# A decoder block on eight cores: a second home for half of the heads' sums, one more full home for weight loads, and a load queue in the order of use

## The chip, the cores and the metric

The kernel runs on the 8 cores of one Trainium2 chip. Each core computes 64 of the 512 output tokens, all from its own copy of the inputs; the cores exchange nothing. The time is that of the slowest core in device microseconds, the median of several executions.

## The reference

`x` is (1, 512, 1024) float32; 16 meta tokens are put in front. All arithmetic is float32. Cut to what matters:

```
h = h + 0.5 * swiglu(rmsnorm(h, norm_ffn1), gate1, up1, down1)      # d_ff = 2816
u = rmsnorm(h, norm_mix)
gq, gk, gv, gr, glr, dq, dk, dv, iq, ik, iw, ga, gb = split(u @ w_in)
y_a = gla_mixer(gq, gk, gv, gr, glr, ...)         # 4 heads, gated linear attention, silu(gr)
y_b = dsa_mixer(dq, dk, dv, iq, ik, iw, rel_bias) # 8 heads, softmax over the top 128 keys of an indexer
merged = sigmoid(ga) * (y_a @ w_up_a) + sigmoid(gb) * (y_b @ w_up_b)
h = h + merged @ w_out
h = h + 0.5 * swiglu(rmsnorm(h, norm_ffn2), gate2, up2, down2)
out = rmsnorm(h, norm_final)[:, 16:]
```

## The kernel before

**Stages.** A core takes a window of 528 tokens that ends with its own 64. FFN1 and the projections that need all tokens (the shared key of the indexer, the gates, the keys of gated linear attention) run over the whole window, feature-major, with each weight tile split into a high and a low part (L753, up to about 457 us). What follows concerns the core's own 64 tokens: the own products of `u` with iq, gq, dq, gr, ga, gb (`own_mm`, L790), the key products dq x wk (`key_query`, L933), the transposes of `u` into token-major `utok` (L960), the logits (L1012), the weighted sums of tokens (`weighted`, L1027 and L1031), values, merge, FFN2 and the final norm.

**The heads' sums.** Values are not projected per token. For each head the normalized weights are first multiplied with `u` in token-major form, which gives a 1024-vector per own token and head, and only that is multiplied with dv. `weighted(m, ...)` makes one of 8 groups of 128 features. The groups go first over the 4 heads of the linear attention (into `zTg`, read by `gla_values` with gv0 and gv1), then over half of the 8 attention heads (half 0), then over the other half (half 1). The halves are made of heads 0, 1, 4, 5 and 2, 3, 6, 7 (`pair_heads`). ScalarE copies each group from PSUM into `zT` (L684), which has room for all 8 heads, 16 KB per partition. `values(0)` multiplies half 0 with dv0 and stands behind group (1, 0), that is half 1, m = 0; `values(1)` (dv1) follows the last group.

**Weight loads.** The weights of the own-token stages come as 40 loads of up to 16 KB per partition (2 MB in all; the four f2 loads 1.5 MB, fd5 1 MB), on the one DMA queue of SyncE (SP). `LOADS` gives their order. The names: wk0/wk1 the key weights, gr/ga/gb the gates, gv0/gv1 and dv0/dv1 the values, ua, ub, wo the merge, f0g0 to f2u1 the gate and up weights of FFN2 in three column chunks, fd0 to fd5 its down weights. The first five go into the five homes of the ring in four pieces each while FFN1 runs. Each later one takes the home that was given free first: `BEFORE[n]` is the load that had it, and SP waits for the counter that says that its last reader is done (`ring_free`, or `late_free` for the first load of a late home). SP works in order, so a load that waits for its home holds back all behind it.

Five *late homes* appear in other tensors' space once those are done: `gla` (first used by dv1), `bias` (ub0), `rows` (ub1), `tokens` (f0u1), which comes free with the last of the 24 groups of sums, and `values` (fd5), 8 KB only, over `zTg`, which comes free with gv1. fd5 is half a load and is therefore taken out of the order: it is issued ahead of f0u1 (L399 to L403). The homes of the others: f0g0 waits for ua0, f0g1 for ua1, f0u0 for dv0, f1g0 for dv1, f1g1 and f1u0 for ub0 and ub1, f1u1 and f2g0 for wo0 and wo1, f2g1 to f2u1 for f0g0 to f0u0, fd0 to fd4 for f0u1, f1g0, f1g1, f1u0 and f1u1. At the start: wk1 waits for iq, gr0 for gq, gr1 for dq0, ga0 for dq1, ga1 for wk0, gb0 for wk1.

**TensorE's order around the first part:** dq0, dq1, transposes, gr0, transposes of dq, gr1 (L790), then eight key products with transposes between them, then `utok`, then the logits.

Of the kernel before, what the change touches and what calls it, by code (L numbers as in the profile page):

```python
# [25 lines left out]
ACT = mybir.ActivationFunctionType  # L26
# [3 lines left out]
P = 128  # L30
D = 1024
KT = D // P
# [3 lines left out]
OWN = SEQ // CORES  # L36
# [8 lines left out]
AH, DH = 8, 128  # L45
# [21 lines left out]
PART = BANK // 2  # L67
# [17 lines left out]
for _n in PARTS:  # L85
    for _ft in range(_f, _f + _n):
# [10 lines left out]


FF_CHUNKS = ((0, 512), (512, 512), (1024, 384))
LOADS = (["iq", "gq", "dq0", "dq1", "wk0", "wk1", "gr0", "gr1", "ga0", "ga1", "gb0", "gb1", "gv0", "gv1",  # L100
          "ua0", "ua1", "dv0", "dv1", "ub0", "ub1", "wo0", "wo1"]
         + [f"f{c}{w}{i}" for c in range(len(FF_CHUNKS)) for w in "gu" for i in range(2)]
         + [f"fd{i}" for i in range(6)])
# [2 lines left out]
LOAD = {name: s for s, name in enumerate(LOADS)}  # L106
EARLY = RING
PIECES = 4
EARLY_EVERY, EARLY_FROM = 2, 8

LATE = {"gla": LOAD["dv1"], "bias": LOAD["ub0"], "rows": LOAD["ub1"], "tokens": LOAD["f0u1"],
        "values": LOAD["fd5"]}

SLOT, BEFORE = [], []
for _s in range(len(LOADS)):
# [19 lines left out]
def build(nc, io):  # L135
    ctx = ExitStack()
    with ctx:
# [8 lines left out]
        def region(start, end=arena_bytes):  # L146
            cur = [start]

            def put(name, shape, dt=F32):
                size = int(np.prod(shape[1:])) * (1 if dt == U8 else 4)  # L150
                off = cur[0]
                cur[0] = off + (size + 31) // 32 * 32
                assert cur[0] <= end, (name, cur[0], end)
                return nc.alloc_sbuf_tensor_at(name, shape, dt, offset=base + off)
            put.here = lambda: cur[0]
            return put

        put = region(0)
# [38 lines left out]
        B0 = put.here()  # L197
# [10 lines left out]
        put = region(H0, A0)  # L208
# [3 lines left out]
        put = region(H0, A0)  # L212
# [3 lines left out]
        put = region(A0, B0)  # L216
        utok0 = put("utok0", [P, D], F32R)
        utok = put("utok", [P, len(CHUNKS) - 1, D])
        R1 = put.here()
        zT = put("zT", [P, KT, AH * OWN])  # L220
        G0 = put.here()
        zTg = put("zTg", [P, KT, GH * OWN])
        R2 = put.here()
        X = put("X", [P, NL, GH * OWN])
        ga, gb, gr = (put(n, [P, BANK]) for n in ("ga", "gb", "gr"))
# [6 lines left out]
        put = region(A0, R1)  # L232
# [3 lines left out]
        put = region(A0, R1)  # L236
# [70 lines left out]
        def pair_heads(x, half):  # L307

            return x.rearrange("p (a b n) -> p a b n", a=2, b=2)[:, :, half, :]

        late = {}
        for n, start, end in (("bias", P1, arena_bytes), ("rows", H0, A0), ("gla", C0, P0), ("tokens", A1, R1),
                              ("values", G0, R2)):
            late[n] = region(start, end)(f"late_{n}", [P, min(RCOLS, (end - start) // 4)])

        def ring_at(name):

            s_ = SLOT[LOAD[name]]
            return late[s_][:, :] if s_ in late else ring[:, s_, :]
# [34 lines left out]
        @block.sync  # L354
        def _(sp):
            def stream(g):
                kind = STREAM[g]
                if kind[0] == "down":
                    _, m, k0, n = kind
                    src, cols = io["w_down1"][m][:, k0 * P:(k0 + n) * P], n * P  # L360
                elif kind[0] in ("gate", "up"):
                    src, cols = io["w_up1"][2 * kind[1] + (kind[0] == "up")], KT * P
                else:
                    src, cols = io["w_all"][0 if kind[0] == "misc" else 1 + kind[1]], KT * P
                if g >= RAW:
                    sp.wait_ge(s["w_lo"], g - RAW + 1)
                sp.dma_start(raw[:, g % RAW, 0:cols], src).then_inc(raw_in[g % RAW], 16)

            def own(name, cut=slice(None)):
                n, cols = LOAD[name], load_cols(name)  # L370
                if BEFORE[n] in late_free:
                    sp.wait_ge(*late_free[BEFORE[n]])
                elif BEFORE[n] is not None:
                    sp.wait_ge(*ring_free(LOADS[BEFORE[n]]))
                if name == LOADS[RING - 1]:
                    sp.wait_ge(s["lvl_cast"], 1)
                sp.dma_start(ring_at(name)[:, 0:cols][:, cut], io["w_own"][n][:, 0:cols][:, cut])\
                  .then_inc(ring_in[SLOT[n]], 16)

            stream(0)  # L380
            for n in range(KT // 2):
                sp.dma_start(hT[:, 2 * n:2 * n + 2, :], io["xT"][:, 2 * n:2 * n + 2, :]).then_inc(h_in[n], 16)
                if n == 1:
                    stream(1)
            for g in range(2, RAW):
                stream(g)
            for t, name in ((ident, "ident"), (admit, "admit"), (stack, "stack"), (masks, "lvlmask"), (wlr, "w_lr")):
                dst = t[GLR, :] if name == "w_lr" else t[:, :, :] if name == "lvlmask" else t[:, :]
                sp.dma_start(dst, io[name]).then_inc(s["consts2"], 16)
            for g in range(RAW, G_END):  # L390
                stream(g)
                if g == 4:
                    sp.wait_ge(s["rstd_ok"], 1)
                    sp.dma_start(oneh[:, :], io["oneh"]).then_inc(s["biases"], 16)
                    sp.dma_start(relb[:, :], io["rel_bias"]).then_inc(s["biases"], 16)
                piece, rest = divmod(g - EARLY_FROM, EARLY_EVERY)
                if rest == 0 and 0 <= piece < EARLY * PIECES:
                    n, i = divmod(piece, PIECES)
                    own(LOADS[n], slice(i * RCOLS // PIECES, (i + 1) * RCOLS // PIECES))  # L399
            for name in LOADS[EARLY:-1]:  # L400
                if LOAD[name] == LATE["tokens"]:
                    own(LOADS[-1])
                own(name)  # L403
            for c in range(2):
                sp.wait_ge(s["out_ok"], c + 1)
                sp.dma_start(io["out"][:, c * PART:(c + 1) * PART], outtok[:, c * PART:(c + 1) * PART]).then_inc(s["out_st"], 16)
            sp.wait_ge(s["out_st"], 32)
# [52 lines left out]
        def _(act):  # L460
# [220 lines left out]
            for half in range(2):  # L681
                for m in range(KT):
                    act.wait_ge(s["zt_mm"], (half + 1) * KT + m + 1)
                    act.activation(pair_heads(zT[:, m, :], half), pb[:, m % 2, 0:PART].rearrange("p (a n) -> p a n", a=2),  # L684
                                   ACT.Copy).then_inc(s["zt_ok"], 1)
                    if (half, m) == (0, 3):
                        act.wait_ge(s["yat_mm"], 1)
                        act.activation(halves(yaT[:, :].rearrange("p (k t) -> p k t", t=OWN)), by_token(3), ACT.Copy)\
                           .then_inc(s["yaT_ok"], 1)
                    if (half, m) == (1, 1):  # L690
                        yb_out(0)
# [45 lines left out]
        def _(pe):  # L737
# [331 lines left out]
            def values(c):  # L1069

                name = f"dv{c}"
                pe.wait_ge(*loaded(name))
                for j in range(2):
                    for k in range(KT):
                        if j == 0:
                            pe.wait_ge(s["zt_ok"], (c + 1) * KT + k + 1)
                        for g in range(2):
                            h = 4 * g + 2 * c + j
                            o = j * 2048 + (2 * k + g) * DH
                            mm = pe.matmul(pb[g * OWN:(g + 1) * OWN, YB_BANKS[c], j * DH:(j + 1) * DH],  # L1080
                                           zT[:, k, h * OWN:(h + 1) * OWN], ring_at(name)[:, o:o + DH],
                                           start=k == 0, stop=k == KT - 1)
                mm.then_inc(s["ring_used"], 1)

# [7 lines left out]
            for half in range(2):  # L1092
                for m in range(KT):
                    pe.wait_ge(s["zt_ok"], (half + 1) * KT + m - 1)
                    weighted(m, m % 2, lambda x: pair_heads(x[:, 0:AH * OWN], half),
                             lambda x: x.rearrange("p (a n) -> p a n", a=2))
                    if (half, m) == (0, 1):
                        pe.wait_ge(s["ya_ok"], 2)
                        transposes(3, yatok, 4).then_inc(s["yat_mm"], 1)
                    if (half, m) == (0, 4):  # L1100
                        pe.wait_ge(s["yaT_ok"], 1)
                        own_product(4, ("ua0", "ua1"), lambda k: yaT[:, k * OWN:(k + 1) * OWN], BANK)
                    if (half, m) == (1, 0):
                        values(0)
                    if (half, m) == (1, 5):
                        part_T(6, ybtok, 0, "yb_ev", "ybt_mm")
# [510 lines left out]
```

## Time and profile before

| | |
|---|---|
| time, median of 3 runs | 708.58 us (708.46 to 709.35) |
| profiled execution | 709.27 us; span of its slowest core (6) 707.5 us |
| spans of the cores 0 to 7 | 706.4, 700.4, 701.2, 706.7, 704.2, 699.4, 707.5, 698.7 us |
| TensorE busy (matmul) | 681.8 us, 96% of the span |
| VectorE, ScalarE, GpSimd busy | 272.2, 209.6, 190.8 us |
| HBM read | 122.42 MB, 173 GB/s over the span |

The span runs from the first to the last instruction of a core; the profiled execution's own time is 1.8 us more. A row of the timeline gives the start, the time from the first start to the last end, engine, line, operation, output and inputs, shape and count, and in brackets the idle time of the engine before it and what ended it. A float32 matmul stands in the trace as two instructions. Times are us from the start of the span.

### The profile page before, as it was taken

The numbers are of one execution on the slowest core, as the hardware profiler recorded it, in microseconds if no ns is written. First come the engines' busy times: TensorE is split into PE (matmuls) and PEld (weight loads), VectorE is DVE, ScalarE is ACT, GpSimd is POOL, SyncE is SP. The second block draws the span as 40 slices with busy tenths as digits, with TensorE's granted clock in tenths as the row PEclk, the third lists the DMA queues.
The fourth block names the chain that finished last, engine by engine and source line by source line (L and its number), as shares of the span: only waits on it lengthen the run. The fifth ranks groups of instructions, "written<-read, shape, count | busy, mean of one in ns | idle before, by whom it ended". The sixth has DMA issues, their size and how long they took to land. (4 is left out here: it accounts for less than half of the span.)

```text
span 707.5 us, 11489 instructions; the slowest of 8 cores (698.7 to 707.5 us)
## 1 busy us (share of the span) xinstructions
PE 681.8 (96%) x5079; PEld 583.6 (82%) x5079; DVE 272.2 (38%) x346; ACT 209.6 (30%) x328; POOL 190.8 (27%) x134
## 2 busy tenths in 40 slices
PE   8999999999999999999999989989999999999875
PEld 8999999999999999999999987726667768753343
DVE  3553543463246324632463955592532000011101
ACT  4632322222222222222222722128624321111010
POOL 0144524542544254426442631100260000000000
PEclk9999999999999999999999999999999999999998
DMA  8346636623732144214311423367963799799991
GB/s 233 101 130 170 215 94 184 211 92 115 216 120 65 48 130 124 61 46 138 121 55 46 140 77 144 119 245 251 321 261 109 290 330 331 279 303 322 329 361 52
DMA packets 24505, 123.44 MB, mean 174 GB/s; under 512 B 2864, under 2 KB 5680, under 8 KB 19976
## 3 DMA queue, kind: packets, MB, share of 16 engines
q1 hardware_dynamic: 23488, 121.21, 52.8%
q10 hardware_dynamic: 968, 1.51, 0.6%
q8 instruction: 40, 0.66, 0.4%
q14 instruction: 9, 0.07, 0.0%
HBM read 122.42 MB, written 0.28 MB: 173 GB/s over the span
## 5 line engine op out<-in xcount | busy, mean ns | idle before, releaser
L415 POOL TENSOR_TENSOR wl<-raw,wh 128x1024 fp32r<-128x1024 f32 (+2 forms) x94 | 170.9, 1822 | 263.1 <-ACT wh L468 237.8
L753 PE MATMUL pb<-xh,wh 128*128 128x264 f32 x784 | 161.5, 287 | 5.2 <-DVE xl L1221 4.0
L753 PE MATMUL pb<-xl,wh 128*128 128x264 f32 x784 | 160.7, 286 | 0.0
L753 PE MATMUL pb<-xh,wl 128*128 128x264 f32 x784 | 160.4, 286 | 0.0
L468 ACT ACTIVATE wh<-raw 128x1024 fp32r<-128x1024 f32 (+2 forms) x97 | 80.6, 831 | 258.6 <-PE pb L753 235.6
L753 PEld LDWEIGHTS pb<-xh,wh 128*128 128x128 f32 x784 | 122.5, 189 | 7.2 <-issue 3.1
L753 PEld LDWEIGHTS pb<-xl,wh 128*128 128x128 f32 x784 | 122.2, 189 | 0.0
L753 PEld LDWEIGHTS pb<-xh,wl 128*128 128x128 f32 x784 | 122.2, 190 | 0.0
L753 PE MATMUL pb<-ah,wh 128*128 128x264 f32 x352 | 71.8, 285 | 0.0
L753 PE MATMUL pb<-ah,wl 128*128 128x264 f32 x352 | 71.6, 285 | 0.0
L753 PE MATMUL pb<-al,wh 128*128 128x264 f32 x352 | 71.6, 285 | 0.0
L1290 DVE SCALAR_TENSOR_TENSOR hT<-pb,hT 128x528 f32<-128x528 f32 x48 | 33.6, 706 | 71.7 <-PE pb L753 71.7
L753 PEld LDWEIGHTS pb<-ah,wh 128*128 128x128 f32 x352 | 54.8, 189 | 0.1
L753 PEld LDWEIGHTS pb<-al,wh 128*128 128x128 f32 x352 | 54.6, 188 | 0.0
L753 PEld LDWEIGHTS pb<-ah,wl 128*128 128x128 f32 x352 | 54.5, 188 | 0.0
L1269 DVE TENSOR_TENSOR g<-zg,sg 128x528 f32<-128x528 f32 x22 | 41.4, 1881 | 18.8 <-ACT sg L525 18.8
L1031 PE MATMUL pb<-pT,utok 128*128 128x256 f32 x192 | 44.7, 379 | 0.0
L1278 DVE TENSOR_TENSOR al<-actf,ah 128x528 fp32r<-128x528 f32 x22 | 35.7, 1621 | 19.0 <-ACT ah L529 19.0
L1241 DVE TENSOR_TENSOR zg<-pb,rstd 128x528 f32<-128x528 f32 x22 | 15.6, 707 | 64.0 <-PE pb L753 60.2
L1031 PEld LDWEIGHTS pb<-pT,utok 128*128 128x128 f32 x192 | 34.8, 190 | 4.2
L790 PE MATMUL pb<-ring,u 128*64 128x512 f32 (+1 forms) x176 | 32.5, 519 | 2.2 <-DMA ring<-in_w_own 2.2
L1012 PE MATMUL pb<-u,qkT 128*128 128x264 f32 x128 | 29.6, 388 | 0.0
(265 smaller groups left out, 614.2 us busy)
## 6 DMA issues: line engine op xcount, KB each, us to landing
ring<-in_w_own SPq DMA_DIRECT2D x19, 2048.0 KB, 11.8
raw<-in_w_up SPq DMA_DIRECT2D x44, 512.0 KB, 3.8
ring<-in_w_own SPq DMA_DIRECT2D x20, 512.0 KB, 5.0
raw<-in_w_down SPq DMA_DIRECT2D x32, 256.0 KB, 2.7
late_gla<-in_w_own SPq DMA_DIRECT2D x3, 2048.0 KB, 15.6
late_bias<-in_w_own SPq DMA_DIRECT2D x3, 2048.0 KB, 21.4
late_rows<-in_w_own SPq DMA_DIRECT2D x3, 2048.0 KB, 18.5
ring<-in_w_own SPq DMA_DIRECT2D x4, 1536.0 KB, 23.5
```

Of the source, the lines that this page charges most:

```text
L415: pool.tensor_tensor(wl[:, g % SPLIT, 0:cols], raw[:, g % RAW, 0:cols], f(wh[:, g % SPLIT, 0:cols]), ALU.subtract).then_inc(s["w_lo"], 1)
L468: act.activation(wh[:, g % SPLIT, 0:cols], raw[:, g % RAW, 0:cols], ACT.Copy).then_inc(s["w_hi"], 1)
L753: mm = pe.matmul(pb[:, b + i, 0:HALF], w, x[:, k, i * HALF:(i + 1) * HALF], start=k == 0 and n == 0, stop=k == kts - 1 and n == 2)
L790: mm = pe.matmul(pb[g * OWN:(g + 1) * OWN, bank, 0:n], x(k0 + k), ring_at(name)[:, c:c + n], start=k0 + k == 0, stop=k0 + k == KT - 1)
L1012: mm = pe.matmul(pb[:, 2 * (t % 2) + i, 0:HALF], qkT[:, k, t * P:(t + 1) * P], u[:, k, i * HALF:(i + 1) * HALF], start=k == 0, stop=k == K ...
L1031: mm = pe.matmul(out(pb[:, bank, 0:PART]), utok[0:n, c - 1, m * P:(m + 1) * P], rows(pT[0:n, c - 1, :]), start=False, stop=c == len(CHUNKS ...
L1241: dve.tensor_tensor(two(dst), wide(PAIR[g]), two(rstd[:, :]), ALU.mult).then_inc(s["evac"], 1)
L1269: dve.tensor_tensor(g2[:, :], zg[:, :], sg[:, :], ALU.mult).then_inc(s["gated"], 1)
L1278: dve.tensor_tensor(al[:, k, :], actf[:, :], f(ah[:, k, :]), ALU.subtract).then_inc(s["act_lo"], 1)
L1290: dve.scalar_tensor_tensor(out=two(hT[:, m, :]), in0=wide(PAIR[g]), scalar=0.5, in1=two(hT[:, m, :]), op0=ALU.mult, op1=ALU.add).then_inc( ...
```

## The change

The order of loads brings gr0 and gr1 ahead of wk0 and wk1. `zT` holds the four heads of one half only, 8 KB per partition, and half 1 is written over half 0. Its first two groups (m = 0, 1) would overwrite what `values(0)` still has to read, so they go into `gr`, whose last reader is the normed rows of linear attention (`ya_ok`), and `values(0)` stands behind group (1, 1) instead of (1, 0). The heads stand densely in either half. The 8 KB won lie beside `zTg`, and the late home `values` has now 16 KB, from the same release (gv1); its first load is f0g0. `tokens` starts with f1g0. No load stands out of the order, and fd5 is the last to be issued. So f0g0 waits for gv1, f0g1 for ua0, f0u0 for ua1, f0u1 for dv0, f1g0 for the 24 groups, f1g1 for dv1, f1u0 and f1u1 for ub0 and ub1, f2g0 and f2g1 for wo0 and wo1, f2u0 to fd5 for f0g0, f0g1, f0u0, f0u1, f1g0, f1g1, f1u0 and f1u1. At the start gr1 waits for iq, wk0 for gq, wk1 for dq0, ga1 for gr0, gb0 for gr1.

```diff
-LOADS = (["iq", "gq", "dq0", "dq1", "wk0", "wk1", "gr0", "gr1", "ga0", "ga1", "gb0", "gb1", "gv0", "gv1",
+LOADS = (["iq", "gq", "dq0", "dq1", "gr0", "gr1", "wk0", "wk1", "ga0", "ga1", "gb0", "gb1", "gv0", "gv1",
...
-LATE = {"gla": LOAD["dv1"], "bias": LOAD["ub0"], "rows": LOAD["ub1"], "tokens": LOAD["f0u1"],
-        "values": LOAD["fd5"]}
+LATE = {"gla": LOAD["dv1"], "bias": LOAD["ub0"], "rows": LOAD["ub1"], "tokens": LOAD["f1g0"],
+        "values": LOAD["f0g0"]}
...
-        zT = put("zT", [P, KT, AH * OWN])
-        G0 = put.here()
+        zT = put("zT", [P, KT, PART])
+        Z1 = put.here()
+        G0 = region(Z1 + 4 * KT * PART).here()
+        put = region(G0, B0)
...
+        def zT_of(half, m):
+
+            return gr[:, m * PART:(m + 1) * PART] if half and m < 2 else zT[:, m, :]
...
-                              ("values", G0, R2)):
+                              ("values", Z1, R2)):
...
-            for name in LOADS[EARLY:-1]:
-                if LOAD[name] == LATE["tokens"]:
-                    own(LOADS[-1])
+            for name in LOADS[EARLY:]:
                 own(name)
...
-                    act.activation(pair_heads(zT[:, m, :], half), pb[:, m % 2, 0:PART].rearrange("p (a n) -> p a n", a=2),
-                                   ACT.Copy).then_inc(s["zt_ok"], 1)
+                    if (half, m) == (1, 0):
+                        act.wait_ge(s["ya_ok"], 2)
+                    act.activation(zT_of(half, m), pb[:, m % 2, 0:PART], ACT.Copy).then_inc(s["zt_ok"], 1)
...
-                            h = 4 * g + 2 * c + j
+                            h = 2 * g + j
...
-                                           zT[:, k, h * OWN:(h + 1) * OWN], ring_at(name)[:, o:o + DH],
+                                           zT_of(c, k)[:, h * OWN:(h + 1) * OWN], ring_at(name)[:, o:o + DH],
...
-                    if (half, m) == (1, 0):
+                    if (half, m) == (1, 1):
                         values(0)
```

## Rows read from the trace of the kernel before

**Rows 1.** The page: share of the DMA engines and rate, 40 slices
```profile
DMA  8346636623732144214311423367963799799991
GB/s 233 101 130 170 215 94 184 211 92 115 216 120 65 48 130 124 61 46 138 121 55 46 140 77 144 119 245 251 321 261 109 290 330 331 279 303 322 329 361 52
```

**Rows 2.** Chain of waits from 440 us: start, us, what
```profile
460.51 10.07 DMA ring<-in_w_own
...
658.31 37.15 DMA ring<-in_w_own
...
695.50 6.85 PE pb L1201 x48
```

**Rows 3.** Timeline of TensorE, 425 to 500 us
```profile
464.21 3.65 PE L790 MATMUL pb<-ring,u 128*64 128x512 f32 x16
...
470.63 3.65 PE L790 MATMUL pb<-ring,u 128*64 128x512 f32 x16 [2.18 <-DMA ring<-in_w_own]
...
479.71 1.08 PE L933 MATMUL pb<-ring,dqT 128*64 128x512 f32 x4
```

**Rows 4.** Timeline of the SP queue, four windows of an issue each
```profile
432.82 0.33 SPq L377 DMA_DIRECT2D ring<-in_w_own  x1
...
565.71 0.33 SPq L377 DMA_DIRECT2D ring<-in_w_own  x1
...
594.21 0.43 SPq L377 DMA_DIRECT2D late_values<-in_w_own  x1
...
607.20 0.33 SPq L377 DMA_DIRECT2D late_tokens<-in_w_own  x1
```

**Rows 5.** Stretches: length, busy time by engine, granted clock, DMA share, GB/s
```profile
584.70:605.10 20.40, 20.40 (x148) 18.04 (x146) 0.00 (x0) 3.68 (x10) 0.00 (x0) 1.00 0.92 332
605.10:617.60 12.50, 12.02 (x128) 8.89 (x129) 0.85 (x2) 1.94 (x6) 0.00 (x0) 1.00 0.69 249
617.60:637.00 19.40, 19.40 (x168) 10.74 (x166) 3.21 (x8) 2.11 (x6) 0.00 (x0) 1.00 0.96 312
637.00:658.30 21.30, 21.30 (x102) 7.23 (x100) 2.42 (x4) 3.33 (x5) 0.00 (x0) 1.00 0.98 318
...
695.50:702.40 6.90, 6.82 (x48) 3.96 (x48) 0.45 (x2) 0.43 (x2) 0.00 (x0) 0.79 0.00 0
```

**Rows 6.** Line L377, the load issued at 565.71 (wo1): time to landing
```profile
DMA to landing us min/median/max: 18.9/18.9/18.9
```

**Rows 7.** Line L377, the load issued at 594.21 (fd5): time to landing
```profile
DMA to landing us min/median/max: 10.9/10.9/10.9
```

**Rows 8.** Timeline of VectorE, 455 to 636 us
```profile
480.67 0.43 DVE L1356 TENSOR_SCALAR score<-score 128x528 f32<-128x528 f32 x1
...
512.51 0.71 DVE L1399 TENSOR_TENSOR pr<-pb,strip 128x528 f32<-128x528 f32 x1 [2.88 <-ACT ke L626]
...
568.16 0.88 DVE L1446 SCALAR_TENSOR_TENSOR yatok<-pb,orstd,gr 128x256 f32<-128x256 f32 x2
```

**Rows 9.** Timeline of TensorE, 582 to 707 us
```profile
590.09 3.71 PE L1080 MATMUL pb<-ring,zT 128*64 128x128 f32 x64
...
663.95 5.38 PE L790 MATMUL pb<-ring,x2T 128*64 128x384 f32 x32
671.43 3.67 PE L1201 MATMUL pb<-late_tokens,actT 128*64 128x256 f32 x32 [2.10 <-DMA late_tokens<-in_w_own]
...
678.03 5.29 PE L1201 MATMUL pb<-late_gla,actT 128*64 128x256 f32 x32 [2.45 <-DMA late_gla<-in_w_own]
...
689.11 3.67 PE L1201 MATMUL pb<-late_rows,actT 128*64 128x256 f32 x32 [1.98 <-DMA late_rows<-in_w_own]
695.50 5.09 PE L1201 MATMUL pb<-ring,actT 128*64 128x256 f32 x32 [2.72 <-DMA ring<-in_w_own]
```

**Rows 10.** Timeline of ScalarE, 540 to 636 us: copies of the sums
```profile
588.34 0.38 ACT L684 ACTIVATE zT<-pb 128x256 f32<-128x256 f32 x1 [1.47 <-PE pb L1031]
```

**Rows 11.** Timeline of TensorE on core 0, 456 to 475 us
```profile
470.12 5.35 PE L790 MATMUL pb<-ring,u 128*64 128x512 f32 x16 [2.39 <-DMA ring<-in_w_own]
```

## The prediction

> **What bounds the kernel now.** I read the page first: TensorE is busy nearly everywhere, but in the last slices but one the memory traffic stands at 300 to 360 GB/s, while in earlier ones it falls to half [rows 1]. The chain of waits then says where a load sets the time. In the last 270 us there are two such places: a wait for a weight load that ends at 470.58, and the 37.15 us before 695.46, in which the last load of the kernel is on its way [rows 2]. Behind that load TensorE has 6.85 us of work. Everything else in the chain is TensorE's own work, so a gain has to come from one of the two places, or from the order of TensorE's work.
>
> The first place in TensorE's order of time: the product with gr0 starts at 464.21, and the one with gr1 at 470.63, after 2.18 us of idle time [rows 3]. gr1 was issued only at 460.51, when dq0 gave its home free, and landed 10.07 us later [rows 2].
>
> The second place is a matter of when loads may start. From 658.3 on TensorE only waits and eats: fd0 at 671.43, fd1 at 678.03, fd3 at 689.11, fd4 at 695.50, each after an idle time that a DMA ended, 9.25 us in the four [rows 9]. fd4 landed 37 us after its issue [rows 2]: it queues behind others, so what counts is how many bytes stand ahead of it and where the DMA engines lay idle. They did so before 617.6: from 605.1 to 617.6 their share is 0.69 and the rate 249 GB/s, against 0.92 to 0.98 and 312 to 332 GB/s in the stretches around [rows 5]. The cause is the SP queue: fd5 was issued at 594.21 [rows 4] and landed 10.9 us later, at 605.1 [rows 7], and the next load (f0u1) was issued at 607.20, at the end of the second half's sums [rows 4].
>
> **The change, part by part.**
>
> (1) *gr ahead of wk.* With the new order gr0 has the fifth home and is brought in pieces during FFN1, and gr1 follows iq, whose home came free when the load at 432.8 was issued [rows 4]. It is there 20 us before it is wanted. The 2.18 us of idle time go. Does another wait take its place? wk0 follows gq and goes out 17 us before the old gr1; it is wanted when gr1 is done. wk1 takes the old place of gr1: issued at 460.51, landed at 470.6 [rows 2]. It is wanted by the fifth key product, which began at 479.71 [rows 3] and would begin at 477.5. So 7 us are left. DVE's list of the largest scores ends at 481.1 and is wanted by its first logits, at 512.51 [rows 8]; ACT's and POOL's chains of the gates start at the end of the key products and move along. So the whole 2.18 us reach the stages behind: every release of a home there comes 2.18 us earlier. On core 0 the product behind this wait also ran 1.70 us longer (5.35 instead of 3.65 us) after 2.39 us of idle time [rows 11]; that core, 1.1 us behind core 6 in its span, gains 4.1 us here, so core 6 stays the one to count with. Term: -2.2 us. Below: 0, if a wait for wk0 or wk1 replaces it; above: -4.1.
>
> (2) *The second half's sums written densely, two of them into gr; values(0) one group later.* ACT's 16 copies keep their size, 128x256, 0.38 us each [rows 10]. TensorE's matmuls are the same in number and shape; values(0), 3.71 us [rows 9], and the group of sums behind it change places, and the sum of the two stays. The copy of its result goes out after the copy of group (1, 1) in either order, and its reader comes 7 us later. A group takes 1.9 us by the spacing of the copies (0.38 us and the 1.47 us of idle time that ends with the next sums [rows 10]), so the home of dv0 comes free 1.85 us later, and f0u1 now waits for it: at 593.80 + 1.85 - 2.18 = 593.5, long before its turn on the DMA engines. Term: 0; without that cover it would be 1.85 us. gr itself was last read for the normed rows, until 569.04 [rows 8], so the copies into it wait for nothing.
>
> (3) *A full home from gv1's release on.* wo1 was issued at 565.71 by the same release [rows 4] and landed 18.9 us later, at 584.6 [rows 6]. f0g0 now stands right behind it instead of waiting for ua0; the queue never empties there. What matters is that f0g1, f0u0 and f0u1 move up too, so that the four loads f0g0 to f0u1 are all issued by 593.5. Between 584.6 and 605.1 three loads and a half landed (f0g0, f0g1, f0u0, fd5), 5.86 us per full load. So the four would land by 584.6 - 2.18 + 4 x 5.86 = 605.9. The hole at 605 to 607 is thus filled with work that used to come after it.
>
> (4) *Every load from the tokens home on, one place further.* This is the main term. Before, f0u1 took that home at 607.20; now f1g0 does, at the same event, 605.0. I went through the homes one by one: f1g1 now waits for what f1g0 waited for (dv1), f1u0 and f1u1 for what f1g1 and f1u0 waited for (ub0, ub1), and so on to fd4, which is released by what released fd3, and fd5, by what released fd4. The queue of issues is the old one with other names. Sizes: from that event to fd3's landing, the old order moved f0u1, four f1, four f2 of three quarters and fd0 to fd3, which is 1 + 4 + 3 + 4 = 12 full loads. From it to fd4's landing the new one moves 4 + 3 + 5 = 12. So fd4 lands in fd3's place: 689.1, where fd3's product starts after its wait [rows 9], less 2.18: 686.9, instead of 695.46. Term beyond the 2.18: -6.4 us. Behind it comes fd5, half a load, 3.1 us later, at 690.0; the products with fd4 last until about 690.4, so it isn't waited for. That fd5 no longer lands early costs nothing as long as this holds; otherwise up to 1 us.
>
> (5) *TensorE behind fd4.* The 48 instructions took 6.85 us, at a mean granted clock of 0.79 [rows 2, 5]: the first 32 took 5.09 us. The 32 of fd3 took 3.67 us, after an idle time of 1.98 us against 2.72 us [rows 9]. With all loads a place earlier, TensorE is done with f2 at 663.95 + 5.38 - 2.18 = 667.2 [rows 9] and finds fd0 and fd1 landed; it then waits about 1 us for fd2 and about 2 us each for fd3 and fd4. That is nearer to fd3's row. Bounds: 0 (as before) and -1.4 us (5.09 - 3.67). The idle times to come lie between those of the two rows on the quicker side, but the slowest of eight cores counts, so I take half: -0.7 us.
>
> Sum: 2.2 + 6.4 + 0.7 = 9.3 us. TensorE's last product ends at 693.0 instead of 702.35, the span is 707.5 - 9.3 = 698.2, and the profiled execution, with 1.8 us around its span, 700.0 instead of 709.27. That execution lay 0.7 us above the median of the runs, so the time is 708.58 - 9.3 = 699.3 us.
>
> A rule that bears on the main term: the Trainium skill, in "DMA: Bandwidth & Descriptors", section "Specifications", gives about 358 GB/s as what HBM lets one core have. By it a load of 2,097,152 B takes 5.86 us at best (an estimate from that page), and the place gained could be worth 0.5 us less than my term. The trace agrees between 584.6 and 605.1, with the same 5.86 us.
>
> **The rivals.** (A) As worked out: 699.3, likely between 697.5 and 701.5. (B) *The loads run faster once the queue is never empty.* After f1g1 ten full loads remain up to fd4's landing; at 5.86 us instead of 6.6 us (2.097 MB at the 318 GB/s of 637 to 658) fd4 lands 7.4 us earlier still, at 679.5, and TensorE becomes the bound: free at 667.2, then five fd products of 3.55 us, 1.8 us for fd5 and 0.6 us of transposes, so an end at 687.4 and a time of 708.58 - 15.0 = 693.6. Against it: with a share of 0.98 that stretch gave no more than 318 GB/s [rows 5]. Half of that speed-up gives 696. (C) *The loads slow down.* All eight cores now keep their DMA engines busy from 538 on; if each of the ten costs 0.5 us more, 5 of the 9.3 us are lost: 704.3. The rate fell from 332 GB/s to 312 between the stretches of [rows 5], so such sizes occur. (D) *The first wait only changes its name.* wk1 or the gate chain is late instead of gr1: the 2.2 us are lost, the place in the queue stays: 701.5. (E) *The other side:* the same mechanism as in C, contention of the eight cores for memory, but past the point where it eats all. That takes 9.3 / 10 = 0.93 us more per load, 7.5 us each or 279 GB/s; there the time is that of before and, at 7.8 us each, 711.6. No stretch with a share above 0.9 went that low [rows 5].
>
> **Chances.** A 0.57, B 0.12, C 0.14, D 0.12, E 0.05. A measurement of this kernel tells about 0.2%, 1.4 us, from no change. E is half slower and half within; a remainder of C comes near the time of before. Faster 0.92, same 0.04, slower 0.04. The range: below, 695.0, into B; above, 704.5, which takes C's middle in; A's own range is 697.5 to 701.5.
>
> **What would show it.** gr1's product starts right behind the transposes, at about 468.4, with no DMA wait; wk1 brings none. f0g0 is issued at about 563.9 and f1g0 at 605.0; the share between 605 and 617 stays about 0.8, as f1g0 still starts on a nearly empty queue. fd4 lands at about 686.9 and fd5 some 3 us behind. TensorE's waits in the stage of the fd loads shrink from 9.25 us to about 5. It would be wrong if fd4 landed by more than 1.5 us elsewhere: then the time per load is what I mis-sized; or if TensorE waited for fd5; or if a new idle time stood before the key products.

## The result and the profile after

The changed kernel takes 700.89 us (median of 4 runs, 699.68 to 702.21) against 708.52 us: ratio 0.9895, 95% interval 0.9876 to 0.9914, so 7.4 us faster (6.1 to 8.8). Forecast were 699.3 us, 9.3 us faster, and a range of 695.0 to 704.5. The profiled execution took 701.92 us; its slowest core is now core 1, with 700.1 us. The mean over the eight spans fell from 703.1 to 696.7 us. Core 6, on which the prediction counted, fell from 707.5 to 696.7 us; the slowest core is now another one, which began its own products at 430.4 us, 1.3 us later than core 6 had before. All times here are of executions in which no core's mean granted clock was below 0.98; for e5 to e8, where there were too few of them, only the cores above 0.98 are compared.

The page of the changed kernel, share of the DMA engines and rate, answers to [rows 1]:

```profile
DMA  8346735833742144214421422549970989999993
GB/s 238 105 126 167 215 94 162 242 92 106 200 147 61 46 135 122 62 46 133 123 61 46 125 91 71 212 164 307 342 277 23 327 271 333 326 321 323 326 341 144
```

From slice 32 on (543 us) no slice but the last is below 271 GB/s. The stretches of core 1 (length, busy time and count of PE, PEld, DVE, ACT, POOL, granted clock, DMA share, GB/s), cut at the landings of wo1, f0u1, f1g0, f1u1, f2u1 and fd3, as in [rows 5]:

```profile
585.10:608.70 23.60, 23.60 (x197) 20.88 (x197) 0.00 (x0) 4.50 (x12) 0.00 (x0) 1.00 0.97 332
608.70:617.20 8.50, 8.02 (x82) 5.27 (x80) 0.84 (x2) 1.15 (x3) 0.00 (x0) 1.00 0.95 324
617.20:637.90 20.70, 20.70 (x172) 10.92 (x170) 3.37 (x9) 3.70 (x7) 0.00 (x0) 1.00 1.00 317
637.90:658.40 20.50, 20.50 (x100) 7.08 (x98) 3.00 (x4) 1.49 (x3) 0.00 (x0) 1.00 1.00 335
658.40:684.40 26.00, 21.23 (x161) 11.25 (x157) 1.24 (x2) 3.15 (x5) 0.00 (x0) 1.00 0.99 330
684.50:695.00 10.50, 10.43 (x80) 6.23 (x80) 0.45 (x2) 0.43 (x2) 0.00 (x0) 0.85 0.42 162
```

The hole that [rows 5] shows behind 605 (share 0.69) is gone: 0.95. TensorE around gr1 on core 1, answering to [rows 3]: the product that waited (gr1's, here the one at 469.65) now follows the transposes at once, and the fifth key product begins at 478.72, 7 us after wk1's landing at 471.5.

```profile
465.48 3.65 PE L795 MATMUL pb<-ring,u 128*64 128x512 f32 x16
469.06 0.65 PE L787 MATMUL pb<-ident,dqtok 128*128 128x128 f32 x4
469.65 3.65 PE L795 MATMUL pb<-ring,u 128*64 128x512 f32 x16
...
478.72 1.08 PE L938 MATMUL pb<-ring,dqT 128*64 128x512 f32 x4
```

The SP queue of core 1, answering to [rows 4]: f0g0 goes out 0.4 us behind wo1, and the load that takes the tokens home at 606.22 is f1g0.

```profile
561.51 3.57 SPq L383 DMA_DIRECT2D ring<-in_w_own  x2
565.12 0.48 SPq L383 DMA_DIRECT2D late_values<-in_w_own  x1
578.21 16.85 SPq L383 DMA_DIRECT2D ring<-in_w_own  x3
606.22 0.33 SPq L383 DMA_DIRECT2D late_tokens<-in_w_own  x1
...
657.34 0.33 SPq L383 DMA_DIRECT2D late_rows<-in_w_own  x1
```

The products with the fd loads on core 1, answering to [rows 9] (fd0 and fd1 lie in `ring`, fd2 in `late_tokens`, fd3 in `late_gla`, fd4 in `late_bias`, fd5 in `late_rows`):

```profile
668.18 3.62 PE L1206 MATMUL pb<-ring,actT 128*64 128x256 f32 x32
...
672.34 3.67 PE L1206 MATMUL pb<-ring,actT 128*64 128x256 f32 x32
677.85 3.67 PE L1206 MATMUL pb<-late_tokens,actT 128*64 128x256 f32 x32 [1.83 <-DMA late_tokens<-in_w_own]
684.48 5.27 PE L1206 MATMUL pb<-late_gla,actT 128*64 128x256 f32 x32 [2.96 <-DMA late_gla<-in_w_own]
689.58 3.62 PE L1206 MATMUL pb<-late_bias,actT 128*64 128x256 f32 x32
693.03 1.90 PE L1206 MATMUL pb<-late_rows,actT 128*64 128x256 f32 x16
```

Two waits with 4.8 us are left of four with 9.25 us. The last wait is for fd3, not for fd4: fd3's product ran at the lower clock (5.27 instead of 3.67 us) and ended at 689.6, and fd4 landed meanwhile, at 689.5, 35.6 us after its issue at 653.90. By these figures the low clock cost 0.1 us here. On the seven other cores fd4 is still waited for, 0.5 to 3.1 us. The chain of waits says the same: the last load in it is fd3.

```profile
649.73 34.70 DMA late_gla<-in_w_own
684.43 0.04 issue
684.48 10.48 PE pb L1206 x80
```

One more reading of the traces carries the rest. The release events are the same on all cores of every kernel, once counted from the issue of dv0 (the first load behind the hole at 525 to 540): the last group of sums is 66.8 us later, ub0's release 78.9 us (76.7 in e9, which moves it). So landings can be compared as times since dv0's issue. Means over the cores of one profiled execution each, cores with a granted clock below 0.98 left out. In e8 dv0 is the second load behind the hole:

| kernel (cores) | dv0's issue | landings since: f0u1 | f1g0 | f1u0 | fd3 | fd4 | end of span |
|---|---|---|---|---|---|---|---|
| before (8) | 538.1 | 75.9 | 81.3 | 96.7 | 148.1 | 154.0 | 165.0 |
| e1, order alone (8) | 536.7 | 76.2 | 82.1 | 96.9 | 148.5 | 153.8 | 164.7 |
| e4, fd5 last (8) | 538.5 | 76.0 | 81.7 | 96.9 | 148.2 | 154.2 | 165.5 |
| e3, dense sums alone (8) | 538.9 | 76.0 | 81.5 | 96.7 | 148.1 | 153.7 | 165.0 |
| e2, homes alone (8) | 538.8 | 68.3 | 76.8 | 90.2 | 141.7 | 147.7 | 159.3 |
| changed (8) | 537.2 | 68.4 | 76.7 | 91.0 | 142.7 | 148.9 | 159.5 |
| e12, changed again (8) | 536.6 | 68.7 | 77.0 | 91.1 | 143.6 | 149.2 | 160.1 |
| e5, a load less before 605 (4) | 536.0 | 63.5 | 75.9 | 90.2 | 141.3 | 147.5 | 158.9 |
| e8, dv1 ahead of dv0 (2) | 536.0 | 67.6 | 76.4 | 89.5 | 141.0 | 146.4 | 157.2 |
| e9, ub0 free early (8) | 537.0 | 68.7 | 76.8 | 90.8 | 142.5 | 148.2 | 159.1 |
| e6, a load less at the end (2) | 536.1 | 67.7 | 76.4 | 90.1 | 135.6 | 140.9 | 153.7 |
| e7, two loads less at the end (6) | 535.6 | 67.9 | 76.3 | 90.0 | 129.1 | 134.7 | 153.7 |

Place for place the queue behind the tokens event runs as before, 0.8 us later. The first load lands at 76.7 (f1g0) instead of 75.9 us (f0u1). The load that waits for ub0 lands at 91.0 (f1u0) instead of 90.2 us (f1g1). The last but one place is reached at 148.9 (fd4) instead of 148.1 us (fd3). So the loads in between were neither quicker nor slower. The 0.8 us arise at the start: f0u1 was still on its way for 1.6 us after the event at 66.8.

### The profile page after: what moved, and what is told of

The parts are those of the page before. It is cut to its first block and busy times, and to the rows that moved or that the text cites. A ratio compares the mean times of both kernels' runs of the same rounds, so it can differ in the third digit from the quotient of the medians.

```text
span 700.1 us, 11490 instructions; the slowest of 8 cores (693.2 to 700.1 us)
## 1 busy us (share of the span) xinstructions
PE 680.3 (97%) x5079; PEld 582.3 (83%) x5079; DVE 271.7 (39%) x346; ACT 209.8 (30%) x328; POOL 190.3 (27%) x134
## 5 line engine op out<-in xcount | busy, mean ns | idle before, releaser
L758 PE MATMUL pb<-xl,wh 128*128 128x264 f32 x784 | 160.1, 285 | 0.0
L1274 DVE TENSOR_TENSOR g<-zg,sg 128x528 f32<-128x528 f32 x22 | 42.9, 1952 | 18.8 <-ACT sg L529 18.8
L1283 DVE TENSOR_TENSOR al<-actf,ah 128x528 fp32r<-128x528 f32 x22 | 35.6, 1620 | 19.0 <-ACT ah L533 19.0
```

The source lines that it names most:

```text
L758: mm = pe.matmul(pb[:, b + i, 0:HALF], w, x[:, k, i * HALF:(i + 1) * HALF], start=k == 0 and n == 0, stop=k == kts - 1 and n == 2)
L1274: dve.tensor_tensor(g2[:, :], zg[:, :], sg[:, :], ALU.mult).then_inc(s["gated"], 1)
L1283: dve.tensor_tensor(al[:, k, :], actf[:, :], f(ah[:, k, :]), ALU.subtract).then_inc(s["act_lo"], 1)
```

## The experiments

**e1, the load order alone.** On the kernel before:

```diff
-LOADS = (["iq", "gq", "dq0", "dq1", "wk0", "wk1", "gr0", "gr1", "ga0", ...
+LOADS = (["iq", "gq", "dq0", "dq1", "gr0", "gr1", "wk0", "wk1", "ga0", ...
```

> The kernel before with gr0 and gr1 ahead of wk0 and wk1 in the load order, nothing else. Theory (the idle time before gr1's product is worth itself behind it): the product with gr1 starts without a DMA wait, every later release comes about 2.2 us earlier, and the time falls by 2.2 to 4 us, to 704.5 to 706.5. Rival (the wait only changes its name, or the weight loads at the end absorb it): no change, 708.5 within 0.7.

Measured: 706.61 against 708.33 us, ratio 0.9977 (0.9961 to 0.9992), 1.6 us faster (0.6 to 2.8). No DMA wait stands before gr1's product. In the table dv0 goes out 1.4 us earlier, and from there on the times are those of before. The wait doesn't change its name, and the weight loads at the end don't absorb it in this trace. The time lies just above the theory's 704.5 to 706.5; the 2.2 us are still inside the interval. The mean over all cores of all executions says more clearly that it is less: 0.9 us (96 and 232 cores, standard error 0.3).

**e2, the homes alone.** The changed kernel with the old order of wk and gr:

```diff
-LOADS = (["iq", "gq", "dq0", "dq1", "gr0", "gr1", "wk0", "wk1", "ga0", ...
+LOADS = (["iq", "gq", "dq0", "dq1", "wk0", "wk1", "gr0", "gr1", "ga0", ...
```

> The changed kernel with wk0 and wk1 put back ahead of gr0 and gr1. Theory: the wait before gr1 is back, but each load from the tokens home on still stands one place further, so 5 to 6.5 us of the gain stay: 702 to 703.5, and 2 us more than the changed kernel. Rival (the two parts aren't additive, the homes fill whatever the first wait costs): equal to the changed kernel, 701.

Measured: 702.79 us, ratio 0.9934 (0.9915 to 0.9953), 4.7 us faster than before (3.3 to 6.0). The wait is back. On core 0, the slowest, TensorE stands still for 2.51 us and then runs gr1's product at the lower clock:

```profile
464.59 3.65 PE L795 MATMUL pb<-ring,u 128*64 128x512 f32 x16
...
471.34 5.35 PE L795 MATMUL pb<-ring,u 128*64 128x512 f32 x16 [2.51 <-DMA ring<-in_w_own]
```

1.6 and 4.7 us make 6.3 us of the 7.4; the rest lies within the three intervals. So the parts add as far as these intervals can tell.

**e3, the dense sums alone.** The changed kernel with the old order, homes and issues; `zT_of`, the copies into `gr` and the place of `values(0)` stay:

```diff
-LATE = {... "tokens": LOAD["f1g0"], "values": LOAD["f0g0"]}
+LATE = {... "tokens": LOAD["f0u1"], "values": LOAD["fd5"]}
-                              ("values", Z1, R2)):
+                              ("values", G0, R2)):
-            for name in LOADS[EARLY:]:
+            for name in LOADS[EARLY:-1]:
+                if LOAD[name] == LATE["tokens"]:
+                    own(LOADS[-1])
```

> The changed kernel's dense sums with the first two groups of the second half in gr and values(0) one group later, but the old load order, the old homes (8 KB for values, fd5 in it, out of order). Theory: the term of this step is zero: 708.5 within 0.7. Rival (the later release of dv0's home, 1.85 us, reaches the end, as f0u0 waits for it): up to 1.9 us slower, 710.4.

Measured: 707.83 us, ratio 0.9992 (0.9981 to 1.0002): no difference that can be told. f0u0, which waits for dv0's home, is issued 55.3 instead of 53.4 us after dv0's issue, but f0u1 lands at 76.0 instead of 75.9: the 1.85 us do not reach the end.

**e4, fd5 in its turn.** The kernel before with the plain loop:

```diff
-            for name in LOADS[EARLY:-1]:
-                if LOAD[name] == LATE["tokens"]:
-                    own(LOADS[-1])
+            for name in LOADS[EARLY:]:
                 own(name)
```

> The kernel before with fd5 issued in its turn at the very end instead of ahead of f0u1; its 8 KB home is as before. Theory: fd4 lands where it did, since the DMA engines lay idle around 605 for want of a free home, and the half load behind it lands 2.5 to 3.1 us later, while TensorE still works on fd4: 708.5, at most 0.7 more. Rival (the tail is bound by bytes, and a load taken out of the hole is paid at the end): 2.5 to 3 us slower, 711 to 711.5.

Measured: 708.49 us, ratio 1.0010 (0.9998 to 1.0022). fd4 lands 154.2 us after dv0's issue as against 154.0: half a load taken out of the hole and put at the end costs at most 1.6 us and not 2.5. fd5 is not waited for, as rows of TensorE on its slowest core (2) show (fd0 to fd5 lie in `late_tokens`, `late_gla`, `late_bias`, `late_rows`, `ring` and `late_values`):

```profile
671.73 5.35 PE L1199 MATMUL pb<-late_tokens,actT 128*64 128x256 f32 x32 [2.07 <-DMA late_tokens<-in_w_own]
...
690.93 5.36 PE L1199 MATMUL pb<-late_rows,actT 128*64 128x256 f32 x32 [3.37 <-DMA late_rows<-in_w_own]
696.12 3.62 PE L1199 MATMUL pb<-ring,actT 128*64 128x256 f32 x32
699.57 1.90 PE L1199 MATMUL pb<-late_values,actT 128*64 128x256 f32 x16
```

So the gain doesn't come from putting the queue in order; it needs the full home.

**e5 to e8.** For these four the mean span over the cores is compared, not the time. The kernel before, run beside them, has a mean span of 700.8 us (72 cores, standard error 0.4). The changed kernel was not run beside them. In the batch of e9 to e12 its mean span lies 6.3 us below that of before (695.8 and 702.2 us, standard errors 0.4), which is the measure for the numbers here. That the change is worth the same 6.3 us among the cores compared in e5 to e8 is assumed and not shown. The two batches do differ by about 1 us: up to fd0 e6 and e7 are the changed kernel, yet their f1u0 lands at 90.0 to 90.1 us instead of 91.0, and the kernel before has 700.8 instead of 702.2 us. In the table, too, the rows of e5 to e8 are therefore best compared with each other.

**e5, a load less ahead of the tokens event; e6 and e7, one and two less at the end.** The changed kernel without half of the columns of some loads; the products use stale data for them:

```diff
+                if name in ("f0g1", "f0u0"):      # e5; e6: ("fd0", "fd1"); e7: ("fd0", "fd1", "fd2", "fd3")
+                    cols //= 2
                 sp.dma_start(ring_at(name)[:, 0:cols][:, cut], io["w_own"][n][:, 0:cols][:, cut])\
```

> The changed kernel, loading only the first half of f0g1 and of f0u0 (the products use what lies in the other half): one full load's bytes, 6.2 us of transfer, are left out ahead of the tokens event at 605 to 606. Theory (the loads behind wait for homes, at the tokens event and at ub0's release, not for the engines): f1u0 on land as before, 0 to 1.5 us faster than the changed kernel, so 699.5 to 701. Rival (from 565 on the queue is bound by bytes alone): 5 to 6 us faster, 695.

> The changed kernel, loading only the first half of fd0 and of fd1: the same bytes left out, but behind the last release that matters. Theory: fd4 and fd5 land about 6 us earlier, and TensorE, free of the f2 products about 20 us before its end, becomes the bound: 5 to 6 us faster than the changed kernel, 695 to 696. Rival (TensorE or the granted clock already sets the end): at most 2 us faster, 699.

> The changed kernel, loading only the first half of fd0 to fd3: two full loads' bytes left out. Theory (case B of the prediction, TensorE as the bound): little more than with half of the bytes left out, 694 to 695.5, since TensorE works through the fd products without a wait. Rival (still bound by bytes): 12 us faster than the changed kernel, 689.

Measured, against before: e5 6.4 us less (20 cores, standard error 0.6), e6 10.9 us less (30, 0.3), e7 11.1 us less (30, 0.35). Less the 6.3 us of the change, the same bytes are thus worth 0.1 +- 0.9 us ahead of 605 and 4.6 +- 0.8 us at the end. In e5 f0u1 lands 4.2 us earlier than in e6 (63.5 and 67.7), and f1g0, which cannot be issued before the last group of sums, only 0.5 us (75.9 and 76.4). In one execution of e6 all eight cores were above 0.99; it took 694.74 us. A second load less brings nothing any more: fd3 and fd4 land 6 us earlier in e7 and the span ends at the same 153.7. TensorE is the bound there; core 5 of e6, where nothing is waited for:

```profile
666.26 3.62 PE L1208 MATMUL pb<-ring,actT 128*64 128x256 f32 x32
...
670.29 3.67 PE L1208 MATMUL pb<-ring,actT 128*64 128x256 f32 x32
673.79 3.62 PE L1208 MATMUL pb<-late_tokens,actT 128*64 128x256 f32 x32
677.25 3.62 PE L1208 MATMUL pb<-late_gla,actT 128*64 128x256 f32 x32
680.70 3.62 PE L1208 MATMUL pb<-late_bias,actT 128*64 128x256 f32 x32
684.15 1.90 PE L1208 MATMUL pb<-late_rows,actT 128*64 128x256 f32 x16
```

**e8, dv1 ahead of dv0.**

```diff
-            for name in LOADS[EARLY:]:
+            queue = LOADS[EARLY:]
+            i = queue.index("dv0")
+            queue[i:i + 2] = ["dv1", "dv0"]
+            for name in queue:
                 own(name)
```

> The changed kernel with dv1 issued ahead of dv0: its home is free about 10 us before that of dv0, while the DMA engines lie idle. Theory (homes set the times of all loads from 561 on, so a load that lands earlier in the hole at 525 to 540 changes nothing behind): 701, within 0.7 of the changed kernel. Rival (bytes from here on set the end): 5 to 6 us faster, 695.

Measured: 6.7 us less than before (32 cores, standard error 0.4), so 0.4 +- 0.8 us better than the changed kernel. In its trace dv1 is issued 10.0 us before dv0 and lands 2.1 us before dv0's issue, so the edit does fill the hole. A load moved into the idle time at 525 to 540 is worth nothing that can be told, and not 5 us. In the profiled execution fd4 lands at 146.4 us, 1 us earlier than in e5, but these are two cores.

**e9, ub0 free early.** The changed kernel; `order` is a new argument of `part_mm`, by default the order of before:

```diff
-            part_mm(1, ub, ybT, 1, first)
+            part_mm(1, ub, ybT, 1, first, order=range(KT)).then_inc(s["ring_used"], 1)
             part_T(3, mtok, 0, "m_ok", "mt_mm")
-            part_mm(1, ub, ybT, 1, second).then_inc(s["ring_used"], 2)
+            part_mm(1, ub, ybT, 1, second, order=range(KT)).then_inc(s["ring_used"], 1)
```

> The changed kernel with the second column pass of the ub product in natural feature order, so that ub0's home is given free after its own four features, about 2.2 us before ub1's instead of with it; f1u0 waits for it. Theory (from 605 to 618 releases set the landings): f1u0 and all behind it land 1 to 2 us earlier, 699 to 700 where the changed kernel has 700.9. Rival (the engines' rate sets them): no change.

Measured: 700.92 us, ratio 0.9894 (0.9878 to 0.9909), against 0.9886 for e12: no gain. The theory fell here, the rival held. f1u0 was issued 76.7 instead of 78.9 us after dv0 and landed at 90.8 instead of 91.0 to 91.1. At that point the engines' rate already sets the landing; the release that matters is the one before, of the tokens home.

**e10, the last two loads in halves, and e11, both.** The changed kernel:

```diff
+LAST = ("fd4", "fd5")
...
+        second_in = {"fd4": (s["strip_in"], 16 * (TILES + 1)), "fd5": (s["gnorm_in"], 32)}
...
+                pieces = [(cut, ring_in[SLOT[n]])]
+                if name in LAST:
+                    pieces = [(slice(0, cols // 2), ring_in[SLOT[n]]), (slice(cols // 2, cols), second_in[name][0])]
...
+                for part in (ks[:h], ks[h:]):
+                    if part and part[0] != ks[0]:
+                        pe.wait_ge(*second_in[name])
```

> The changed kernel with fd4 and fd5 each loaded in two halves that TensorE waits for one by one. Theory (the end is fd4's landing plus what TensorE has left behind it): TensorE has 0.9 us instead of 3 us left behind the last landing, 1 to 2 us faster than the changed kernel, 699 to 700. Rival (TensorE is by now the bound there, or smaller pieces cost transfer time): no change or up to 1 us slower.

> Both of the last two edits together on the changed kernel. Theory: their gains add, 2 to 4 us faster than the changed kernel, 697 to 699. Rival: no change.

> The changed kernel again, unaltered, as the measure for the other three on the same chip: 699 to 702, ratio 0.987 to 0.992 to the kernel before.

Measured: e10 699.30 us, ratio 0.9875 (0.9857 to 0.9892); e11 700.02 us, 0.9879 (0.9863 to 0.9894); e12, the changed kernel, 700.71 us, 0.9886 (0.9871 to 0.9902). By the time of the slowest core none is apart from e12, and e11's theory of 697 to 699 us did not come true. The mean spans (32 cores each, standard error 0.4) are 694.6, 694.0 and 695.8 us, so 1.3 and 1.8 us less, each +- 0.6. That the split helps is likely and not shown.

## Why the prediction was right, and where its sizes were off

- **(1) gr ahead of wk.** The mechanism is shown by e1: the wait goes, none takes its place, all behind moves up. The term was 2.2 us; 1.6 us were measured (0.6 to 2.8), and dv0's issue moved by 1.4 us in the mean. I read the term on the slowest core of one execution; in the same trace cores 1 and 5 waited only 0.30 and 0.40 us for gr1, and the mean of the eight is 1.4 us. Which core is slowest changes between executions; that the time therefore takes less of the term than that one core does fits this, and is not tested by itself. The choice of core 6 as the one to count with missed too: core 1 is the slowest after.
- **(2) Dense sums, gr, values(0) later: zero.** Shown by e3, whose interval runs from 0.1 us slower to 1.3 us faster.
- **(3) and (4) The full home, one place further.** Shown by e2 with e3 and e4: the full home is what gains, the dense sums and the queue in order alone do not. The prediction's landing place holds: fd4, counted from dv0's issue, lands at 147.7 to 149.2 us, fd3 before at 148.1. The term of 6.4 us was too large, though. Two things made it so. The distance from fd3's to fd4's landing before was 5.9 us in the mean of the cores (4.9 to 6.7) and 6.4 on core 6. And the step "fd4 lands in fd3's place" left out that f0u1 is still on its way at the tokens event: by (3) it lands at 605.9, 0.9 us after the event at 605.0, and (4) let that cost nothing. Measured were 1.6 us, and the whole queue behind it came 0.8 us late (1.1 in e12). fd4 landed 4.8, 5.1 and 6.3 us earlier in e12, the changed kernel and e2; why e2's fd4 came quicker is open. e5 and e8 fit the view that the order in which the bytes move earlier hardly counts, as the tokens event sets the start again; both lean on the 6.3 us of another batch.
- **The 5.86 us per load.** They are the spacing of landings between 584.6 and 605.1. The rate in the same stretch is 332 GB/s [rows 5], which makes 6.3 us per load: f0g0 was issued at 579.17, and part of its bytes had moved before 584.6. So by its rate that stretch does not agree with the figure that the prediction sets beside it; only one slice of the page, at 672 to 690 us, reaches it, with 361 GB/s [rows 1]. As a spacing of landings the figure held: 23.6 us from wo1's to f0u1's landing on core 1, 5.9 us for each of the four.
- **(5) The clock behind fd4.** 0.7 us forecast. From fd4's landing to the end of the span the mean core took 11.0 us before and 10.6, 10.9 and 11.6 us in the changed kernel, e12 and e2: no gain that stands out. From the slowest core to the slowest it was 1.4 us (12.0 us on core 6 before, 10.6 on core 1 after, where fd4's and fd5's products both ran at full clock). Its size stays open.
- **The signs named ahead.** TensorE's waits in the fd stage: about 5 us forecast, 4.8 on core 1. f0g0's and f1g0's issues: 563.9 and 605.0 forecast, 563.1 and 604.2 on core 6, 565.1 and 606.2 on core 1. fd4's landing on core 6: 686.9 forecast, 686.1. The share behind 605 was forecast as 0.8 and is 0.95.
- **The rivals.** D is excluded by e1. Neither B's speed-up nor C's and E's slow-down came in the changed kernel: from the place of f1g1 (f1u0 after) to that of fd3 (fd4 after) nine full loads took 57.9 us before and 57.9 us after, in the mean of the cores. The stretches of core 1 behind 617 run at 317 to 335 GB/s with a share of 0.99 to 1.00, those of core 6 before at 312 to 318 [rows 5]. (E's 711.6 us are 711.3 by its own figures; nothing hangs on it.) B names the bound that comes next: with one load less TensorE sets the end, at 694.74 us in e6. So some 5 us are left in the waits for the fd loads. That a further home would gain no more than that is an inference; none was tried.

So the 9.3 us were made of 2.2 + 6.4 + 0.7. In the two profiles, slowest core against slowest core, the span fell by 7.4 us, of which 1.0 lie ahead of dv0's issue (540.4 to 539.45), 5.0 between it and fd4's landing (155.05 to 150.0) and 1.4 behind. By the kernels with one part each it is 1.6 + 4.7 and about 1 us that the intervals leave open. Both ways say the same of the term that was most off: (4), a place in the queue, is worth about 5 us and not 6.4. It was read on one core and one pair of loads, half a microsecond above the mean, and the 0.8 us that f0u1 holds up the queue were left out. Term (5) showed no gain in the mean. The time came within 1.6 us of the forecast because the events of (1) and (4) came where they were said to.

## What to carry to other kernels

Where a queue of loads waits for homes, write down for each load the event that frees its home. Ahead of a release that can't be moved, bytes saved or moved earlier were worth nothing that could be told here (0.1 +- 0.9 us for 2 MB); behind the last of them a load was worth some 5 of the 6 us that it takes, until TensorE, which eats them, became the bound. Read the size of a stall over all cores: the four slowest cores of the profile before waited 2.2 to 2.4 us for gr1, the four others 0.3 to 0.8, and the next execution has another slowest core.

## What the runs showed of the hardware

- After a wait for a load, the next product ran at full or at reduced clock, and in these rows the length of the wait does not tell which: 32 matmul instructions took 3.67 us behind 1.98 us of idle time [rows 9] and behind 3.00 us (e10, core 3), but 5.27 us behind 2.96 us (changed kernel, core 1) and 5.35 us behind 2.07 us (e4, core 2). Over all cores of nine profiles (before, changed, e1 to e4, e9, e10, e12), 102 such products stand behind a wait of 2.0 to 3.5 us, and half of them, 51, took more than 4.5 us. The granted clock of the stretch with the 5.27 us was 0.85 in the mean. Such a product takes 1.6 to 1.7 us more, as much as the whole first part of the change is worth, unless a load lands meanwhile.
- Issuing a 2 MB load 2.2 us earlier, with one more load ahead of it in the queue, left its landing where it was: 90.8 us against 91.0 to 91.1 (e9).

Two rows of e10's slowest core (3), the products with fd2 and fd3, for the first point:

```profile
675.47 3.62 PE L1215 MATMUL pb<-late_tokens,actT 128*64 128x256 f32 x32
682.10 3.67 PE L1215 MATMUL pb<-late_gla,actT 128*64 128x256 f32 x32 [3.00 <-DMA late_gla<-in_w_own]
```
